# The MLP up product as three 256-column matmuls into one half of a PSUM bank

**Profiler page.** One profiled execution on the slowest core, in us unless ns is written; L12 is line 12 of the kernel. 1 busy time (PEld: TensorE's weight loads), 2 busy tenths in 40 slices (PEclk: granted clock), 3 DMA queues, 4 the chain that ended last, 5 costly groups with the idle time before them and its releaser, 6 DMA issues.

```text
span 799.0 us, 11069 instructions
## 1 busy us (share of the span) xinstructions
PE 791.6 (99%) x4150; PEld 658.6 (82%) x4150; DVE 532.9 (67%) x716; ACT 423.0 (53%) x608; POOL 111.0 (14%) x136
## 2 busy tenths in 40 slices
PE   8999999999999999999999999999999999999998
PEld 7998977778878788888888888887778888888886
DVE  7557987767686767576555656678766756666561
ACT  5646655654756554464444454548674544434440
POOL 0520300000130410030000000078900000000000
PEclk9999999999999999999999999999999999999999
DMA  9961453447656634456665555461314566655531
GB/s 339 349 206 40 158 189 128 141 156 290 218 187 209 208 106 156 161 160 210 210 208 178 189 204 171 151 211 54 140 72 158 178 222 219 210 176 205 173 143 53
DMA packets 76230, 142.52 MB, mean 178 GB/s; under 512 B 2928, under 2 KB 21504, under 8 KB 76064
## 3 DMA queue, kind: packets, MB, share of 16 engines
q1 hardware_dynamic: 74128, 135.08, 50.2%
q0 software_dynamic: 1776, 6.84, 2.4%
q10 hardware_dynamic: 288, 0.10, 0.0%
HBM read 140.95 MB, written 1.05 MB: 178 GB/s over the span
## 4 chain that ended last, share of the span: by engine, by line
PE 97%; DVE 1%; ACT 1%; DMA 0%; issue 0%; ACTq 0%; DVEq 0%
PE bank L1771 60%; PE bank L2150 13%; PE bank L2152 8%; PE bank L1944 2%; PE bank L2012 2%; PE bank L2154 2%; PE bank L1859 2%; PE bank L1793 1%; PE bank L1826 1%; PE bank L1986 1%; PE bank L1912 1%; PE bank L2207 1%; PE bank L1785 1%; PE bank L1992 1%; DMA proj<-in_opening 0%
## 5 line engine op out<-in xcount | busy, mean ns | idle before, releaser
L1771 PE MATMUL bank<-w_hi,a_both 128*128 128x512 f32 (+2 forms) x720 | 226.3, 384 | 0.2
L1189 DVE TENSOR_TENSOR w_lo<-raw,w_hi 128x2048 fp32r<-128x2048 f32 (+2 forms) x67 | 152.6, 2279 | 60.0 <-ACT w_hi L712 58.4
L1652 DVE TENSOR_TENSOR w_lo<-raw,w_hi 128x2048 fp32r<-128x2048 f32 x48 | 110.0, 2292 | 92.0 <-ACT w_hi L1091 91.0
L2150 PE MATMUL bank<-a_both,w_hi 128*128 128x512 f32 x448 | 161.4, 399 | 0.0
L712 ACT ACTIVATE w_hi<-raw 128x2048 fp32r<-128x2048 f32 (+2 forms) x67 | 125.9, 1879 | 62.0 <-PE bank L1771 30.3
L1771 PEld LDWEIGHTS bank<-w_hi,a_both 128*128 128x128 f32 x720 | 134.6, 188 | 22.2 <-issue 2.0
L1091 ACT ACTIVATE w_hi<-raw 128x2048 fp32r<-128x2048 f32 x48 | 92.1, 1918 | 112.8 <-PE bank L1771 50.2
L1771 PE MATMUL bank<-w_hi,b_hi 128*128 128x512 f32 x376 | 148.5, 395 | 0.1
L1771 PE MATMUL bank<-w_hi,b_lo 128*128 128x512 f32 x376 | 146.5, 390 | 0.0
L1771 PE MATMUL bank<-w_lo,b_hi 128*128 128x512 f32 x376 | 146.5, 390 | 0.0
L1771 PE MATMUL bank<-w_lo,a_both 128*128 128x512 f32 (+2 forms) x360 | 135.9, 378 | 0.0
(11 more groups left out here) (237 smaller groups left out, 847.8 us busy)
## 6 DMA issues: line engine op xcount, KB each, us to landing
raw<-in_w_ff SPq DMA_DIRECT2D x64, 1024.0 KB, 5.1
raw<-in_w_in_moba SPq DMA_DIRECT2D x20, 512.0 KB, 4.5
raw<-in_w_merge SPq DMA_DIRECT2D x8, 1024.0 KB, 5.1
raw<-in_w_out SPq DMA_DIRECT2D x8, 1024.0 KB, 5.2
m<-in_w_in SPq DMA_DIRECT2D x6, 880.0 KB, 9.3
raw<-in_w_mem_kv SPq DMA_DIRECT2D x4, 1024.0 KB, 5.2
raw<-in_w_ple_gate SPq DMA_DIRECT2D x4, 1024.0 KB, 5.1
raw<-in_w_in_pool SPq DMA_DIRECT2D x4, 1024.0 KB, 5.1
```

The costliest lines, as they stand in the source:

```text
L1189: dve.tensor_tensor(w_lo[:, v % RING, 0:n], landing[land_slot(v)][:, 0:n], w_hi[:, v % RING, 0:n].bitcast(F32), ALU.subtract).then_inc(lo_ ...
L1652: dve.tensor_tensor(w_lo[:, (base + c) % RING, :], raw[:, (base + c) % RAW, :], w_hi[:, (base + c) % RING, :].bitcast(F32), ALU.subtract). ...
L1771: ins = pe.matmul(banks[t][:, 0:n], xa[:, kt, ts], wa[:, slot, w], start=first and k == 0 and q == 0, stop=last and k == kts - 1 and q == 2)
L2150: pe.matmul(b_hid[f][:, :].rearrange("p (q n) -> p q n", q=2), w_hi[:, slot, w], both_, start=kt == 0, stop=False)
```

**Starting point.**

- median of 3 runs: 799.95 us (799.37 to 800.05)
- the profiled execution: 801.02 us, span 799.0 us
- TensorE matmuls busy: 791.6 us, 99% of the span
- VectorE, ScalarE busy: 532.9 us (67%), 423.0 us (53%)
- up product, 512 columns (L2150, L2154): x448, x64
- up product, 256 columns (L2152): x512
- chain that ended last: PE 97%

**Task.**

```python
u = rms_norm(x, g_mlp[i])
x = x + jnp.square(jax.nn.relu(u @ w_ff1[i])) @ w_ff2[i]
```

**Modification.** The up product becomes three matmuls of 256 columns for each weight block and k tile, all into the first half of the bank; the second half is no longer used. ScalarE applies the ReLU as it reads that half; VectorE squares in SBUF alone. TensorE enters a bank again after ScalarE's read.

```diff
@@ hidden_part (ScalarE)
-                        act.activation(hidden[:, f, :], b_hid[f][:, S:2 * S], ACT.Copy).then_inc(ff_part, 1)
+                        act.activation(hidden[:, f, :], b_hid[f][:, 0:S], ACT.Relu).then_inc(ff_part, 1)
@@ hidden_square (VectorE)
-                    for f in range(4):
-                        dve.wait_ge(ff_part, n * 4 + (f - 3))
-                        dve.tensor_tensor(hidden[:, f, :], b_hid[f][:, 0:S], hidden[:, f, :], ALU.add).then_inc(ff_sum, 1)
-                    dve.wait_ge(ff_sum, n * 4)
-                    dve.scalar_tensor_tensor(hidden, hidden, 0.0, hidden, ALU.max, ALU.mult).then_inc(ff_sq, 1)
+                    dve.wait_ge(ff_part, n * 4)
+                    dve.tensor_tensor(hidden, hidden, hidden, ALU.mult).then_inc(ff_sq, 1)
@@ up (TensorE)
-                            pe.wait_ge(ff_sum, read + (f + 1))
+                            pe.wait_ge(ff_part, read + (f + 1))
                         kt = 4 * half_ + k
-                        both_, hi_, lo_ = a_both[:, kt], a_hi[:, kt, :], b_hid[f][:, 0:S]
-                        if kt < KT - 1:
-                            pe.matmul(b_hid[f][:, :].rearrange("p (q n) -> p q n", q=2), w_hi[:, slot, w], both_,
-                                      start=kt == 0, stop=False)
-                        ins = pe.matmul(lo_, w_lo[:, slot, w], hi_, start=False, stop=False)
-                        if kt == KT - 1:
-                            ins = pe.matmul(b_hid[f][:, :].rearrange("p (q n) -> p q n", q=2), w_hi[:, slot, w], both_,
-                                            start=False, stop=True)
+                        hid = b_hid[f][:, 0:S]
+                        pe.matmul(hid, w_hi[:, slot, w], a_hi[:, kt, :], start=kt == 0, stop=False)
+                        pe.matmul(hid, w_hi[:, slot, w], a_lo[:, kt, :], start=False, stop=False)
+                        ins = pe.matmul(hid, w_lo[:, slot, w], a_hi[:, kt, :], start=False, stop=kt == KT - 1)
```

More of the change, by code:

```diff
@@ L323, in build @@
         ff_up = sem("ff_up")
-        ff_part, ff_sum = sem("ff_part"), sem("ff_sum")
+        ff_part = sem("ff_part")
         ff_sq, ff_hi, ff_lo, rstd_sq = sem("ff_sq"), sem("ff_hi"), sem("ff_lo"), sem("rstd_sq")
```

**Estimate beforehand.** The prediction took TensorE alone as the bound: 512 up-product steps go from 180.5 us to some 177 us, 3 us less, part of it expected to be lost. It forecast 797.8 us, between 794 and 805.

**Effect.** New time over old: 1.0047, so close to no change.

| | before | after |
|---|---|---|
| median | 799.88 us (799.37 to 800.24, 6 runs) | 803.56 us (803.42 to 804.09, 6 runs) |
| TensorE matmuls busy | 791.6 us, x4150 | 795.4 us, x4662 |
| VectorE busy | 532.9 us | 506.4 us |

The ratio is 1.0047 (95% interval 1.0038 to 1.0057): the change costs 3.7 us, by the interval 3.0 to 4.6. The profiled execution of after took 803.52 us; that of before took 801.02 us, longer than any of its six timed ones, so the two spans are not subtracted here and equal stretches are compared instead.

What follows compares the result with a forecast made beforehand.

Steps and rivals of the forecast that it cites:

- the add that VectorE loses: In the up product: VectorE's dropped add lies off the path, since both MLP up lines show 0.0 us idle ahead; no gain.
- the earlier release of the bank: In the up product: the signal to TensorE that comes earlier by the dropped add lies off the path; no gain.
- the pace of a narrow matmul: In the up product: 0.115 us each, three about 0.346 against 0.3525 us a step before; over 512 steps 3 us less.
- a weight load on every 256 columns: In the up product's three narrow matmuls: expected to lose part of the 3 us gain, with no size of its own.
- The rival: In the up product: narrow matmuls take 0.122 us each, 187 us in all, ending at 807 us; slower by over 0.2%: 0.30.

**Why the prediction was wrong.**

The prediction expected 797.8 us, 2 us less than before, and the kernel took 803.56, 3.7 us more. That lies within the stated range of 794 to 805 us, but that range held both signs, and slower by over 0.2% had been given a chance of 0.30.

**The main cause.** In the up product a narrow matmul of 256 streamed columns cannot wholly hide what its 128 stationary columns cost, and the change puts three such matmuls in place of one wide (512 streamed columns) and one narrow. With 128 stationary columns a matmul of 256 took 0.1199 us, with 96 it took 0.1158, with 64 only 0.1133; and with 64 in three quarters of the steps the changed kernel took 797.06 us instead of 803.56. A wide matmul of 512 columns takes 0.2268 us, as much as two narrow ones with 64 stationary columns (0.2266). Two with 128 take 0.2398: splitting the wide matmul costs 13 ns a step, in 512 steps 6.7 us. Some 5 of the 13 ns are given back, because wide and narrow no longer alternate: the step of before took 11.26 us / 32 = 0.352 us where the paces of its two matmuls in long runs add up to 0.347. The step of now takes 3 x 0.1199 = 0.360 us; 8 ns times 512 steps are 4.0 us, against 3.7 measured. The up product of a chunk in the trace of before, TensorE's timeline:

```profile
651.79 0.39 PE L2150 MATMUL bank<-a_both,w_hi 128*128 128x512 f32 x1
...
663.05 0.39 PE L1771 MATMUL bank<-w_hi,b_hi 128*128 128x512 f32 x1
```

**Right: TensorE alone decides, and the reads are off the path.** The prediction gave nothing to the add that VectorE loses and to the earlier release of the bank, from 0.0 us of idle time ahead of the up product. With the new reads and the old matmuls the kernel took 799.96 us against 800.05. VectorE's busy time fell by 26.5 us in the full change, and the time did not follow.

**Wrong: the pace of a narrow matmul.** The failing step was that two narrow matmuls in a row take 0.23 us from start to start, 0.115 each, so that three make 0.346 us, 6 ns less than the step of before. Three took 0.360, 8 ns more. Two in a row, behind a wide one, are not a long run. In the trace of after the first interval behind the down product is 0.11 us (652.90 to 653.01), and from the second on it is 0.12. What a short group spends shows at its edges, in the interval from the wide one to the first narrow one (0.23 to 0.24 us in the trace of before, against 0.227 in the down product), which the step left out. The prediction also named a weight load on every 256 columns as a loss, but gave it no term: its forecast only stood about 1 us above its sum.

**The rival had the sign and overshot.** The prediction's strongest rival gave the narrow matmul all that a pair of one wide and one narrow takes beyond the down product's 0.227 us, 0.122 us each, and ended at 807 us. They take 0.120. Most of what a pair takes beyond its two paces belongs to alternating: with the matmuls of the old kernel sorted, wide with wide and narrow with narrow, a pair took 0.349 us in place of 0.354 and the kernel 798.8 us against 799.9.

**What it is about the stationary columns.** With the streamed columns halved to 128 and all 128 stationary columns kept, a matmul still took 0.112 us. So this floor, which the stream does not set, is about as long as a stream of 256 columns, 0.113 us with 64 stationary columns. The Trainium skill, "TensorE: Matmul & The Clock Gate", section "LDWEIGHTS (loading the stationary operand)", states columns / 1.2 ns for a load, whatever the rows, from which an estimate for 128 columns is 107 ns; the 0.112 us here lie 5 ns above it. If the floor is the load's, and a load were hidden whenever it is shorter than the stream, neither 128 nor 96 stationary columns would cost anything beside 256 streamed ones; instead the cost rises step by step from 64 to 96 to 128. The Trainium skill, "TensorE: Matmul & The Clock Gate", section "Step-by-step: what each phase is for", says that loading the next weights takes no SBUF read bandwidth from the running matmul. No run here tells whether it is bandwidth that is lost. What is measured is that the pace depends on the number of stationary columns, by 6.6 ns between 64 and 128.

**What stays open.** Fewer stationary columns also mean fewer output rows and a narrower part of the array at work. The runs varied them together, so the load itself is the likely cause of the 6.6 ns, but not separated from these. The 6.6 ns can't come from issuing, since the runs with 64 and 96 columns issue as many instructions. Nor is it shown that the floor of 0.112 us is the load's. That issuing a matmul and its load takes so long is hard to hold: elsewhere in the trace of before, matmuls with 96 stationary columns and 144, 16 or 112 streamed ones, each with a load of its own, go faster, at a granted clock of 1.00; the timeline of TensorE:

```profile
297.31 0.53 PE L2197 MATMUL bank<-m,proj 128*96 128x16 f32 x4
297.67 0.41 PE L2195 MATMUL bank<-m,proj 128*96 128x144 f32 x2
...
299.13 0.53 PE L2197 MATMUL bank<-m,proj 128*96 128x16 f32 x4
```

Eighteen of them lie between 297.31 and 299.13 us, 0.101 us each. Why wide and narrow matmuls in turn lose some 5 ns a pair was not found either; only that sorting them takes most of it away.

**What to carry to other kernels.**

Where TensorE is 99% busy, count the matmuls and their weight loads as well as the streamed columns: here splitting a 512-column matmul into two of 256 with the same weights cost 13 ns each time by the paces of long runs, with not one column more. Take the pace of a short matmul from a full cycle of a long run, edges included, not from two neighbours behind a longer one. Work taken off an engine that nobody waits for, here 26.5 us of VectorE, is worth nothing by itself.

**What the runs showed of the hardware that was not expected.**

- Wide matmuls right behind a run of narrow ones start slow: the first five of the down product in the trace of after take 665.58 - 664.41 = 1.17 us, 0.234 each, against 0.227 later. The granted clock of that stretch was 1.00.
- Behind a short wait the clock was down. In the run with 128 token columns TensorE stood idle for 1.87 us ahead of one down product, and the matmuls behind it went at 0.43 us instead of 0.23, with a granted clock of 0.50 from 638 to 641 us, the 1.2 GHz level; its timeline:

```profile
637.90 0.79 PE L1768 MATMUL bank<-w_hi,b_hi 128*128 128x512 f32 x1 [1.87 <-DVE b_lo L1633]
638.50 0.63 PE L1768 MATMUL bank<-w_lo,b_hi 128*128 128x512 f32 x1
638.92 0.63 PE L1768 MATMUL bank<-w_hi,b_lo 128*128 128x512 f32 x1
...
641.40 0.40 PE L1768 MATMUL bank<-w_hi,b_lo 128*128 128x512 f32 x1
```

  Ahead of the wait, from 628 to 636 us, it had run at 1.00, without a gap until the wait and mostly with matmuls of 128 columns. No run tells whether the wait or these matmuls brought the clock down.
